# A two-layer hybrid decoder trunk: rotating the stages of each tile across the tile loops of all four phases

## The chip, the cores and the metric

The kernel runs on the eight cores of one Trainium2 chip. Each core computes 4096 of the 2 x 16384 positions, with 256 positions ahead of them that it computes again as a halo, so 4352 columns in all; the cores don't talk to each other. The metric is the device time in microseconds of the slowest core, as the median of the runs.

Five instruction queues run in a core: TensorE (PE: matmuls), ScalarE (ACT: activations and copies), VectorE (DVE: elementwise), GpSimd (POOL: here almost only the weights' DMAs) and SyncE (SP: the activations' DMAs). Each queue is worked through in the order in which the program issued it, and an instruction that waits for a semaphore holds up all behind it on its queue.

## The reference

```python
def reference(x, positions, ...):
    for i in range(DEPTH):                       # DEPTH = 2
        h = rms_norm(x, mix_norm_pre[i])
        if i % 2 == 0:
            m = conv_attn_mixer(h, positions, ...)   # [31-tap conv + LayerNorm + SiLU | sliding-window attention]
        else:
            m = short_conv_mixer(h, ...)             # W_out(B * conv3(C * U)),  B, C, U = split(h @ W_in)
        x = x + rms_norm(m, mix_norm_post[i])
        h = rms_norm(x, ffn_norm_pre[i])
        f = conv_glu_ffn(h, ...)                     # (silu(g) * v) @ W_down,  g, v = split(conv3(h @ W_up))
        x = x + rms_norm(f, ffn_norm_post[i])
    return x
```

The model width is 1024 (8 chunks of 128), the feed-forward width 2816 (22 chunks), and there are 8 query heads, 2 key heads, a head size of 64 and a window of 128.

## The kernel before

Activations lie transposed: 128 channels of a chunk on the partitions, positions along the free axis. Four phases follow each other, each with its weights held in the core's memory for the whole phase: phase 1 is the mixer of layer 0 (convolution and attention), then its feed-forward phase, phase 3 is the mixer of layer 1, then its feed-forward phase. A phase reads x from one array in device memory and writes it to another (`xT` to `xsA` to `xsB` to `xsA` to `outT`). Each phase runs over 17 tiles of up to 256 positions; in the last three phases a tile steps on by 254, since a width-3 convolution needs two positions from the left, and the seventeenth tile is a short one of 34 to 38.

A tile goes through three steps, in all phases:

- **prep** (`prep1` L456, `prep` L683, `prep3` L762): `load_x` (L365) brings 128 x 8 x 256 floats into one of two `xt` buffers; `prenorm` (L371) squares them on ACT (`sq<-xt`), sums them over the channels with eight matmuls against ones (`ps<-sq,ones`, in `rms_rstd` L353), takes Sqrt on ACT and the reciprocal on DVE, and scales to `h` with eight DVE operations. In phase 1, prep also loads the positions and makes sine and cosine from them.
- **the body**, called A here. Phase 1: the value, key and query projections with rotary embedding (DVE, `rope` L513), the scores and their Exp; then four gates, a 31-tap convolution as 124 matmuls, the product with the values, four reciprocals on DVE, and a LayerNorm. Feed-forward: 22 pairs of projections, each with two copies on ACT, the convolution on DVE, Silu on ACT and a product on DVE into `actc`. Phase 3: eight chunks with gate products into `ybm`.
- **the end**, called B here: `out_proj_norm_residual` (L380) runs 64 or 176 matmuls into four PSUM banks, ACT squares the banks, eight matmuls sum them, and after Sqrt and reciprocal 16 DVE operations add the scaled result into `xt`; `store_x` (L407) writes `xt` out.

What sets the order is the program's order: each helper (`MM` L289, `ACT` L293, `TT` L303, `STT` L313, `DMA` L286) appends an instruction to its engine's queue, and the waits follow from the buffers that it reads and writes. A buffer of a ring (`Rot` L177) can be written again when its last readers are through. Rings that matter here: `xt` 2, `h` 2, `sq` 1, `stat` 4, `tmp` 3, `actc` 22, `ybm` 8. The loop issues, for tile i: A(i), prep(i+1), B(i), store(i). So the load of tile i+1 stands behind store(i-1) on SP, and takes the `xt` buffer that tile i-1 had.

Of the kernel before, what the change touches and what calls it, by code (L numbers as in the profile page):

```python
# [191 lines left out]
def build_program(debug=False, nphase=4, maxtiles=None, stage=99):  # L192
# [50 lines left out]
    with ExitStack() as es:  # L243
# [97 lines left out]
        stat_rot = Rot(sb, "stat", 4, [128, NT], F32)  # L341
        tmp_rot = Rot(sb, "tmp", 3, [128, NT], F32)
# [64 lines left out]
        def store_x(xt, xb, dst_v, dst_key, s, n, wlo, dst_off=0):  # L407
            wr = dblocks(dst_key, wlo, s + n - wlo) if dst_key else []
            DMA("sp", dst_v[:, :, wlo - dst_off:s + n - dst_off], xt[:, :, wlo - s:n], reads=[xb], writes=wr)

# [45 lines left out]
        def prep1(ti):  # L456
# [28 lines left out]
            return xt, xb, h, hb, Cf, Cfb, Sf, Sfb  # L485

        nxt1 = prep1(0) if ntiles1 > 0 else None
        for ti in range(ntiles1):
            try:
                s, n = ti * NT, NT  # L490
                xt, xb, h, hb, Cf, Cfb, Sf, Sfb = nxt1
                chk(2)

                def proj_into(bk, half, off):
                    for c in range(8):
                        MM(psum[bk][:, half * 256:half * 256 + n], w1in(c, off, 128), h[:, c, 0:n], c == 0, c == 7,
                           [hb, win_b[c]], [pbufs[bk]])

                chk(3)
                bk = palloc()  # L500
                for b in range(NB):
                    for c in range(8):
                        MM(psum[bk][:, b * 128:(b + 1) * 128], h[:, c, b * 128:(b + 1) * 128], w1in(c, 2560, 128),
                           c == 0, c == 7, [hb, win_b[c]], [pbufs[bk]])
                for b in range(NB):
                    for g in range(2):
                        COPY("act", vlo[g][:, (b + 1) * 128:(b + 1) * 128 + 64],
                             psum[bk][:, b * 128 + g * 64:b * 128 + g * 64 + 64], [pbufs[bk]], [b_v[g]])
                        COPY("act", vhi[g][:, (b + 1) * 128 + 64:(b + 2) * 128],
                             psum[bk][:, b * 128 + g * 64:b * 128 + g * 64 + 64], [pbufs[bk]], [b_v[g]])  # L510
                pfree(bk)

                def rope(off_x, off_r, out_ap, out_buf):  # L513
                    bk = palloc()
                    proj_into(bk, 0, off_x)
                    proj_into(bk, 1, off_r)
                    t1, t1b = tmp_rot.next()
                    TT("dve", t1[:, 0:n], psum[bk][:, 0:n], Cf[:, 0:n], ALU.mult, [pbufs[bk], Cfb], [t1b])
                    t2, t2b = tmp_rot.next()
                    TT("dve", t2[:, 0:n], psum[bk][:, 256:256 + n], Sf[:, 0:n], ALU.mult, [pbufs[bk], Sfb], [t2b])  # L520
                    pfree(bk)
                    TT("dve", out_ap, t1[:, 0:n], t2[:, 0:n], ALU.add, [t1b, t2b], [out_buf])

                chk(4)
                for g in range(2):
                    rope(2048 + g * 128, 2304 + g * 128, krot[g][:, 128:128 + n], b_krot[g])
                qr_t = []
                for cq in range(4):
                    qt, qb = qrot_rot.next()
                    rope(1024 + cq * 128, 1536 + cq * 128, qt[:, 0:n], qb)  # L530
                    qr_t.append((qt, qb))
                chk(5)
                pTs = {}
                for g in range(2):
                    for b in range(NB):
                        gblk = ti * NB + b
                        for half in range(2):
                            bk = palloc()
                            msk = mask_af if gblk == HALO // 128 else mask_a
                            MM(psum[bk][:, :], ident, msk, True, False, [b_cst], [pbufs[bk]])  # L540
                            for kb in range(2):
                                kcol = (b + kb) * 128
                                for ii in range(2):
                                    qt, qb = qr_t[2 * g + ii]
                                    col = (kb * 2 + ii) * 128
                                    MM(psum[bk][:, col:col + 128], krot[g][half * 64:(half + 1) * 64, kcol:kcol + 128],
                                       qt[half * 64:(half + 1) * 64, b * 128:(b + 1) * 128], False, kb == 1 and ii == 1,
                                       [b_krot[g], qb], [pbufs[bk]])
                            p_t, p_b = pT_rot.next()
                            ACT(p_t[:, :], psum[bk][:, :], AF.Exp, [pbufs[bk]], [p_b], scale=0.125)  # L550
                            pfree(bk)
                            pTs[(g, b, half)] = (p_t, p_b)
                chk(6)
                for c in range(4):
                    bk = palloc()
                    proj_into(bk, 0, 512 + c * 128)
                    proj_into(bk, 1, c * 128)
                    tg, tgb = tg_rot.next()
                    ACT(tg[:, 0:n], psum[bk][:, 0:n], AF.Tanh, [pbufs[bk]], [tgb], scale=0.5)
                    STT(abuf[c][:, 30:30 + n], tg[:, 0:n], 1.0, psum[bk][:, 256:256 + n], ALU.add, ALU.mult,  # L560
                        [tgb, pbufs[bk]], [b_abuf[c]])
                    pfree(bk)
                acs = []
                for cp in range(2):
                    bk = palloc()
                    for hf in range(2):
                        c = 2 * cp + hf
                        for j in range(31):
                            col = DIAG + (c * 31 + j) * 128
                            MM(psum[bk][:, hf * 256:hf * 256 + n], WA1[:, col:col + 128], abuf[c][:, j:j + n], j == 0, j == 30,  # L570
                               [b_diag, b_abuf[c]], [pbufs[bk]])
                    for hf in range(2):
                        c = 2 * cp + hf
                        src = psum[bk][:, hf * 256:hf * 256 + n]
                        ac, acb_ = ac_rot.next()
                        ACT(ac[:, 0:n], src, AF.Identity, [pbufs[bk], b_small], [acb_], bias=sc(SC_CB + c))
                        s2, s2b = sq2_rot.next()
                        ACT(s2[:, 0:n], src, AF.Square, [pbufs[bk], b_small], [s2b], bias=sc(SC_CB + c))
                        a16, a16b = acb_rot.next()
# [70 lines left out]
                if ti + 1 < ntiles1:  # L650
                    nxt1 = prep1(ti + 1)
# [272 lines left out]
```

How the kernel before makes its waits and increments, by code:

```python
            def run(e, eng):  # L127
                waited = {}
                for op in q[e]:
                    need = {}
                    for d in op.deps:
                        if d.is_dma:
                            k, v = ("d",) + d.dsem, d.dcount
                        else:
                            k, v = ("c", d.eng), d.ms
                        if need.get(k, 0) < v:
                            need[k] = v
                    for k, v in need.items():
                        if waited.get(k, 0) >= v:
                            continue
                        waited[k] = v
                        s = csem[k[1]] if k[0] == "c" else dsem[(k[1], k[2])]
                        eng.wait_ge(s, v)
                    ins = op.fn(eng)
                    if op.is_dma:
                        ins.then_inc(dsem[op.dsem], 16)
                    elif op.used:
                        ins.then_inc(csem[e], 1)
                if e == "sp":
                    for key, op in dma_last.items():
                        if waited.get(("d",) + key, 0) < op.dcount:
                            eng.wait_ge(dsem[key], op.dcount)
```

## Time and profile before

| | |
|---|---|
| median of the runs shown | 5436.35 us (2 runs, 5408.86 to 5463.85) |
| time of the profiled execution | 5332.32 us |
| its span on the slowest core | 5330.8 us (cores 5302.1 to 5330.8) |
| PE busy | 3580.4 us, 67% |
| DVE busy | 3172.8 us, 60% |
| ACT busy | 2255.7 us, 42% |
| chain that ended last, by engine | PE 57%, DVE 21%, ACT 9%, issue 9%, DMA 3% |
| DMA | 196.04 MB, mean 37 GB/s |

The phases are seen in the stores: the first goes out at 175.97 us, the feed-forward phases begin to store at 1726.94 and 4010.27, phase 3 at 3151.78. The last store of phase 1 is issued at 1552.31, 174.6 us ahead of the next phase's first, which is twice the step between stores: the weights are loaded there. Busy shares are means over stages; where an engine stands still in a tile is seen only in the timeline.

### The profile page before, as it was taken

To read this page: it belongs to the slowest core of one execution; us is meant where nothing else is said; L and a number is where in the kernel's file an instruction comes from. 1 tells how busy PE (TensorE), PEld (TensorE's weight loads), DVE (VectorE), ACT (ScalarE), POOL (GpSimd) and SP (SyncE) were. 2 spreads that over 40 slices of the span, in tenths; PEclk is the share of its full clock that TensorE was granted. 3 is DMA by queue.
4 is the path that set the end of the run, shared out by engine and by line. 5 is a ranking of instruction groups with operands and counts; after the bars stand their busy time and mean duration, and the time that the engine had idled before them with its cause. 6 is when DMAs were issued, how large, how long until landed. Compare 5 with 4: busy or idle time off the path is not lost.

```text
span 5330.8 us, 91642 instructions; the slowest of 8 cores (5302.1 to 5330.8 us)
## 1 busy us (share of the span) xinstructions
PE 3580.4 (67%) x31484; PEld 3002.5 (56%) x31484; DVE 3172.8 (60%) x7235; ACT 2255.7 (42%) x4594; POOL 53.9 (1%) x112
## 2 busy tenths in 40 slices
PE   3676766767646686867667457777457767686866
PEld 3564545545435575756656446666446666575755
DVE  4535454444525767667676546666447676767766
ACT  1323333333314655556564422222236564655555
POOL 1000000000000000000000000000000000000000
PEclk9677877778767898989888678888769888898987
DMA  4010100101035010101010142221361011010101
GB/s 80 18 34 18 34 31 21 35 18 34 18 71 98 27 33 17 33 17 33 17 33 26 29 78 49 49 48 47 65 112 33 17 33 25 25 33 17 33 17 19
DMA packets 157884, 196.04 MB, mean 37 GB/s; under 512 B 10096, under 2 KB 145520, under 8 KB 155376
## 3 DMA queue, kind: packets, MB, share of 16 engines
q1 hardware_dynamic: 144032, 139.28, 10.8%
q0 software_dynamic: 13392, 50.89, 5.7%
q8 instruction: 256, 4.19, 0.3%
q14 instruction: 204, 1.67, 0.1%
HBM read 172.86 MB, written 68.18 MB: 45 GB/s over the span
## 4 chain that ended last, share of the span: by engine, by line
PE 57%; DVE 21%; ACT 9%; issue 9%; DMA 3%; another core or an unknown queue 1%; DVEq 1%; ACTq 0%; POOL 0%; SPq 0%; POOLq 0%
PE ps L290 57%; DVE yy L315 8%; ACT sq L300 3%; DVE actc L304 3%; DVE stat L323 3%; ACT ya L300 3%; DVE tmp L315 2%; DVE xt L304 1%; DVE tmp L304 1%; DMA xt<-xsB 1%; DMA xt<-xsA 1%; DMA WAF<-wup 1%; DVEq L143 1%; ACT L300 1%
## 5 line engine op out<-in xcount | busy, mean ns | idle before, releaser
L290 PE MATMUL ps<-h,WAF 128*128 128x256 bf16 (+2 forms) x11968 | 1291.7, 269 | 149.9 <-DMA WAF<-wup 70.7
L290 PEld LDWEIGHTS ps<-h,WAF 128*128 128x128 bf16 x11968 | 1122.0, 99 | 315.0 <-issue 183.5
L290 PE MATMUL ps<-sq,ones 128*128 128x256 bf16 (+3 forms) x1156 | 200.9, 332 | 1449.3 <-ACT sq L300 1449.3
L290 PEld LDWEIGHTS ps<-sq,ones 128*128 128x128 bf16 x1156 | 121.9, 116 | 1512.8 <-issue 1482.6
L323 DVE RECIPROCAL stat<-stat 128x256 f32<-128x256 f32 (+1 forms) x204 | 348.2, 1707 | 1042.7 <-ACT stat L300 1042.7
L315 DVE SCALAR_TENSOR_TENSOR yy<-ub,smallt,yy 128x254 f32<-128x254 f32 (+2 forms) x1496 | 702.0, 469 | 161.6 <-DVE yy L315 7.4
L300 ACT ACTIVATE ya<-ps,smallt 128x254 f32<-128x254 f32 (+2 forms) x1496 | 691.0, 462 | 166.8 <-DVE yy L315 2.8
L315 DVE SCALAR_TENSOR_TENSOR yy<-ub,smallt,ya 128x254 f32<-128x254 f32 (+2 forms) x1496 | 691.8, 462 | 86.6 <-ACT ya L300 86.5
L290 PE MATMUL ps<-h,WA 128*128 128x256 bf16 (+1 forms) x5984 | 692.1, 278 | 39.4 <-DVE tmp L315 29.3
L290 PE MATMUL ps<-actc,WAF 128*128 128x254 bf16 (+2 forms) x5984 | 669.3, 276 | 15.7 <-DVE actc L304 13.9
L290 PEld LDWEIGHTS ps<-h,WA 128*128 128x128 bf16 x5984 | 583.0, 101 | 140.6 <-issue 59.5
L290 PEld LDWEIGHTS ps<-actc,WAF 128*128 128x128 bf16 x5984 | 585.7, 102 | 98.6 <-issue 17.1
L300 ACT ACTIVATE ub<-ps 128x512 f32<-128x512 f32 (+2 forms) x748 | 419.7, 561 | 134.7 <-PE ps L290 134.1
L300 ACT ACTIVATE sq<-ps 128x508 bf16<-128x508 f32 (+4 forms) x272 | 157.4, 579 | 730.9 <-PE ps L290 730.9
L300 ACT ACT_TABLE_LOAD x139 | 178.3, 1283 | 670.1 <-PE ps L290 319.7
L300 ACT ACTIVATE sg<-yy 128x254 f32<-128x254 f32 (+2 forms) x748 | 300.8, 402 | 176.7 <-DVE yy L315 174.2
L304 DVE TENSOR_TENSOR actc<-sg,yy 128x254 bf16<-128x254 f32 (+2 forms) x748 | 299.2, 403 | 1.8 <-ACT sg L300 0.5
L315 DVE SCALAR_TENSOR_TENSOR h<-xt,smallt,stat 128x256 bf16<-128x256 f32 (+3 forms) x544 | 257.9, 474 | 61.2 <-DVE stat L323 7.4
L304 DVE TENSOR_TENSOR xt<-tmp,xt 128x254 f32<-128x254 f32 (+4 forms) x544 | 225.1, 414 | 57.7 <-DVE tmp L315 1.4
L315 DVE SCALAR_TENSOR_TENSOR tmp<-ps,smallt,stat 128x254 f32<-128x254 f32 (+4 forms) x544 | 254.0, 467 | 7.1
L290 PE MATMUL ps<-abuf,WA 128*128 128x256 bf16 x2108 | 244.8, 280 | 0.0
L290 PEld LDWEIGHTS ps<-abuf,WA 128*128 128x128 bf16 x2108 | 210.2, 100 | 31.7
(84 smaller groups left out, 2373.5 us busy)
## 6 DMA issues: line engine op xcount, KB each, us to landing
xt<-xsA SPq DMA_DIRECT2D x32, 1024.0 KB, 6.2
WAF<-wup POOLq DMA_DIRECT2D x16, 1408.0 KB, 48.6
xt<-xT SPq DMA_DIRECT2D x17, 1024.0 KB, 6.5
xsA<-xt SPq DMA_DIRECT2D x17, 1024.0 KB, 4.6
xt<-xsB SPq DMA_DIRECT2D x16, 1024.0 KB, 6.5
xsB<-xt SPq DMA_DIRECT2D x16, 1016.0 KB, 7.4
xsA<-xt SPq DMA_DIRECT2D x16, 1016.0 KB, 7.3
outT<-xt SPq DMA_DIRECT2D x16, 1016.0 KB, 9.7
```

What stands on the lines that cost most here:

```text
L143: eng.wait_ge(s, v)
L290: return S.add("pe", lambda e, o=out, l=lhsT, r=rhs, a=start, b=stop: e.matmul(o, lhsT=l, rhs=r, start=a, stop=b), reads, writes)
L300: return e.activation(out=o, in_=i, func=f, **kw)
L304: return S.add(eng, lambda e, o=out, a=in0, b=in1, p=op: e.tensor_tensor(out=o, in0=a, in1=b, op=p), reads, writes)
L315: e.scalar_tensor_tensor(out=o, in0=a, scalar=s, in1=b, op0=p0, op1=p1), reads, writes)
L323: return S.add("dve", lambda e, o=out, i=in_: e.reciprocal(out=o, in_=i), reads, writes)
```

## The change

A helper, `run_pipeline`, takes the place of the four tile loops. The body A is cut into two functions. In phase 1, A1 is the value, key and query projections, rotary embedding, scores and Exp, and A2 the gates, convolution, attention product and LayerNorm. In the feed-forward phases A1 is pairs 0 to 10 and A2 pairs 11 to 21 with the last product; in phase 3 they are chunks 0 to 3 and 4 to 7. The instructions of a tile stay the same; their order between tiles changes, and four rings change their size. `xt` stays at two buffers and `h` at two.

```diff
-        stat_rot = Rot(sb, "stat", 4, [128, NT], F32)
-        tmp_rot = Rot(sb, "tmp", 3, [128, NT], F32)
+        stat_rot = Rot(sb, "stat", 3, [128, NT], F32)
+        tmp_rot = Rot(sb, "tmp", 2, [128, NT], F32)
...
+        def run_pipeline(nt, prep, A1, A2, Bst):
+            if nt == 0:
+                return
+            st = {0: prep(0)}
+            A1(0, st[0])
+            A2(0, st[0])
+            if nt > 1:
+                st[1] = prep(1)
+            for i in range(nt):
+                if i + 1 < nt:
+                    A1(i + 1, st[i + 1])
+                Bst(i, st[i])
+                del st[i]
+                if i + 2 < nt:
+                    st[i + 2] = prep(i + 2)
+                if i + 1 < nt:
+                    A2(i + 1, st[i + 1])
...
-                if ti + 1 < ntiles1:
-                    nxt1 = prep1(ti + 1)
...
+        run_pipeline(ntiles1, prep1, p1_A1, p1_A2, p1_B)
...
-            act_rot = Rot(sb, "actc%d_" % layer, 22, [128, NT], BF16)
+            act_rot = Rot(sb, "actc%d_" % layer, 33, [128, NT], BF16)
...
-                finish(pend)
-                if idx + 1 < len(tiles):
-                    nxt = prep(*tiles[idx + 1])
...
+            def f_A1(i, st):
+                pairs(st, 0, 11)
+
+            def f_A2(i, st):
+                pairs(st, 11, 22)
+                finish(st)
+
+            def f_B(i, st):
...
+            run_pipeline(len(tiles), prep, f_A1, f_A2, f_B)
...
-            yb_rot = Rot(sb, "ybm", 8, [128, NT], BF16)
+            yb_rot = Rot(sb, "ybm", 12, [128, NT], BF16)
...
+            run_pipeline(len(tiles), prep3, lambda i, st: chunks3(st, 0, 4), lambda i, st: chunks3(st, 4, 8), p3_B)
```

PE's queue in phase 3, between two tiles, before. `ybm,WA` are the 64 matmuls of B, `sq,ones` with 254 columns the sums of B, with 256 columns those of prep, and `h,WA` the body (192 matmuls for eight chunks).

```order
L290 MATMUL ps<-sq,ones 128x256 x8
L290 MATMUL ps<-ybm,WA 128x254 x64
L290 MATMUL ps<-sq,ones 128x254 x8
L290 MATMUL ps<-h,WA 128x256 x192
L290 MATMUL ps<-sq,ones 128x256 x8
```

The same place in the changed kernel:

```order
L290 MATMUL ps<-ybm,WA 128x254 x64
L290 MATMUL ps<-sq,ones 128x254 x8
L290 MATMUL ps<-sq,ones 128x256 x8
L290 MATMUL ps<-h,WA 128x256 x192
L290 MATMUL ps<-ybm,WA 128x254 x64
```

The sums of prep moved from ahead of B(i) to behind the sums of B(i), and they are now those of tile i+2. The 192 matmuls behind them are A2(i+1) and A1(i+2).

ACT's queue in the first feed-forward phase before, from the last Silu of a tile (`sg`) to the first copy of the next pair (`ub`). `sq<-xt` is the Square of prep, `sq<-ps` those of B, `stat` the Sqrt of each. In brackets are the semaphores waited for; `d_sp` ones count DMAs issued by SP.

```order
L300 ACTIVATE sg_1<-yy_5 128x254 [waits c_dve]
L300 ACTIVATE sq<-xt 128x2048 [waits d_sp7]
L300 ACTIVATE stat<-ps,smallt 128x256 [waits c_pe]
L300 ACTIVATE sq<-ps 128x2x254 [waits c_pe,c_act]
L300 ACTIVATE sq<-ps 128x2x254 [waits c_act,c_pe] x2
L300 ACTIVATE sq<-ps 128x2x254 [waits c_pe,c_act]
L300 ACTIVATE stat<-ps,smallt 128x254 [waits c_pe]
L300 ACTIVATE ub_2<-ps 128x512 [waits c_pe]
```

The same place in the changed kernel, where the Silu ahead is that of pair 9 in A1(i+1), and the copy behind is that of the first pair of A2(i+1):

```order
L300 ACTIVATE sg_2<-yy_5 128x254 [waits c_dve]
L300 ACTIVATE sq<-ps 128x2x254 [waits c_pe]
L300 ACTIVATE sq<-ps 128x2x254 [waits c_pe,c_act]
L300 ACTIVATE sq<-ps 128x2x254 [waits c_act,c_pe] x2
L300 ACTIVATE stat<-ps,smallt 128x254 [waits c_pe]
L300 ACTIVATE sq<-xt 128x2048 [waits c_act,d_sp9]
L300 ACTIVATE stat<-ps,smallt 128x256 [waits c_pe]
L300 ACTIVATE ub_1<-ps 128x512 [waits c_pe]
```

Prep's Square and Sqrt moved behind those of B, and ahead of all of A2(i+1).

SP's queue in the first feed-forward phase of the changed kernel; the instructions stand in the same order as before, and each load waits for the store ahead of it:

```order
L287 DMA xsB<-xt 128x8x254 [waits c_dve,d_sp10]
L287 DMA xt<-xsA 128x8x256 [waits d_sp10]
L287 DMA xsB<-xt 128x8x254 [waits d_sp0,c_dve]
L287 DMA xt<-xsA 128x8x256 [waits d_sp0,d_sp1]
```

Nothing moved within this queue; the store is that of tile i and the load that of tile i+2, in both kernels.

## Rows read from the trace of the kernel before

**Rows 1.** Stage windows, one per phase: busy us (instructions) per engine, PEclk, DMA share, GB/s

```profile
175.97:1473.22 1297.25, 878.74 (x7386) 692.89 (x7384) 623.61 (x1321) 420.62 (x795) 0.00 (x0) 0.78 0.08 27
1726.94:3006.20 1279.26, 921.08 (x8177) 798.66 (x8175) 895.47 (x2041) 717.62 (x1455) 0.00 (x0) 0.88 0.10 25
3151.78:3814.33 662.55, 485.27 (x4091) 406.75 (x4089) 413.17 (x871) 169.99 (x345) 0.00 (x0) 0.88 0.20 47
4010.27:5289.24 1278.97, 924.27 (x8178) 800.39 (x8177) 896.15 (x2041) 717.35 (x1455) 0.00 (x0) 0.88 0.12 25
```

**Rows 2.** Timeline of PE, first feed-forward phase, one tile: start, us, instructions, [idle before <-releaser]

```profile
1949.32 1.87 PE L290 MATMUL ps<-sq,ones 128*128 128x256 bf16 x8 [21.15 <-ACT sq L300]
1950.98 20.38 PE L290 MATMUL ps<-actc,WAF 128*128 128x254 bf16 x176
...
1973.11 27.13 PE L290 MATMUL ps<-h,WAF 128*128 128x256 bf16 x247
```

**Rows 3.** Timeline of ACT, same tile

```profile
1947.28 1.89 ACT L300 ACTIVATE sq<-xt 128x2048 bf16<-128x2048 f32 x1
1951.27 1.28 ACT L300 ACT_TABLE_LOAD   x1 [2.09 <-PE ps L290]
```

**Rows 4.** Timeline of DVE, same tile

```profile
1947.77 0.75 DVE L304 TENSOR_TENSOR actc<-sg,yy 128x254 bf16<-128x254 f32 x2
1953.14 1.75 DVE L323 RECIPROCAL stat<-stat 128x256 f32<-128x256 f32 x1 [4.62 <-ACT stat L300]
1955.41 4.61 DVE L315 SCALAR_TENSOR_TENSOR h<-xt,smallt,stat 128x256 bf16<-128x256 f32 x8 [0.53 <-DVE stat L323]
1973.95 1.74 DVE L323 RECIPROCAL stat<-stat 128x254 f32<-128x254 f32 x1 [13.92 <-ACT stat L300]
...
1983.16 0.48 DVE L315 SCALAR_TENSOR_TENSOR yy<-ub,smallt,ya 128x254 f32<-128x254 f32 x1
```

**Rows 5.** Timeline of PE, phase 1

```profile
804.14 8.27 PE L290 MATMUL ps<-h,WA 128*128 128x256 bf16 x64
...
854.13 1.87 PE L290 MATMUL ps<-sq,ones 128*128 128x256 bf16 x8 [23.69 <-ACT sq L300]
855.79 8.06 PE L290 MATMUL ps<-mix,WA 128*128 128x256 bf16 x64
...
889.83 8.10 PE L290 MATMUL ps<-h,WA 128*128 128x256 bf16 x64
```

**Rows 6.** Timeline of SP, first feed-forward phase, before that tile

```profile
1898.15 0.36 SPq L287 DMA_DIRECT2D xsB<-xt  x1
1904.56 0.36 SPq L287 DMA_DIRECT2D xt<-xsA  x1
```

**Rows 7.** DMA issues: queue, count, KB each, median us from issue to landing

```profile
xt<-xsA SPq DMA_DIRECT2D x32, 1024.0 KB, 6.2
...
xsA<-xt SPq DMA_DIRECT2D x17, 1024.0 KB, 4.6
xt<-xsB SPq DMA_DIRECT2D x16, 1024.0 KB, 6.5
xsB<-xt SPq DMA_DIRECT2D x16, 1016.0 KB, 7.4
xsA<-xt SPq DMA_DIRECT2D x16, 1016.0 KB, 7.3
outT<-xt SPq DMA_DIRECT2D x16, 1016.0 KB, 9.7
```

**Rows 8.** Timeline of DVE, phase 3, first and last chunk operations of a tile

```profile
3461.93 0.42 DVE L304 TENSOR_TENSOR cu<-ps,usb 128x256 f32<-128x256 f32 x1
...
3483.89 0.42 DVE L304 TENSOR_TENSOR ybm<-ps,yy 128x254 bf16<-128x254 f32 x1
```

**Rows 9.** Timeline of DVE, phase 1

```profile
847.36 0.28 DVE L320 CAST rt<-posi 128x256 f32<-128x256 int32 x1
...
875.71 0.95 DVE L304 TENSOR_TENSOR tmp<-ps,cs 128x256 f32<-128x256 f32 x2
```

More of the change, by code:

```diff
@@ new lines, in p1_B @@
+        def p1_B(ti, st):
+            s, n, xt, xb = st['s'], st['n'], st['xt'], st['xb']
+            mixk = st['mixk']
+            kch = [(mixk[k][0][:, 0:n], mixk[k][1], wout_b[k]) for k in range(8)]
+            out_proj_norm_residual(kch, lambda k, m: WA1[:, W1OUT + k * D + m * 128: W1OUT + k * D + (m + 1) * 128],
+                                   xt, xb, n, 0, SC_GAIN + (1 * 2 + 0) * 8, s)
+            store_x(xt, xb, xsA_v, "xsA", s, n, s)
+        run_pipeline(ntiles1, prep1, p1_A1, p1_A2, p1_B)
@@ L681, in ffn_phase, with prep, finish, pairs @@
                 s += NT - 2
-            def prep(s, n):
+            def prep(i):
+                s, n = tiles[i]
                 xt, xb = load_x(src_v, src_key, s, n)
                 h, hb = prenorm(xt, xb, n, SC_GAIN + (2 * 2 + layer) * 8)
-                return xt, xb, h, hb
-            nxt = prep(*tiles[0])
-            for idx, (s, n) in enumerate(tiles):
-                xt, xb, h, hb = nxt
-                acts = []
-                def finish(p):
-                    yg, ygb, yv, yvb = p
-                    sg, sgb = sg_rot.next()
-                    ACT(sg[:, 2:n], yg[:, 2:n], AF.Silu, [ygb], [sgb])
-                    at, atb = act_rot.next()
-                    TT("dve", at[:, 2:n], sg[:, 2:n], yv[:, 2:n], ALU.mult, [sgb, yvb], [atb])
-                    acts.append((at, atb))
-                pend = None
-                for j in range(22):
+                return dict(s=s, n=n, xt=xt, xb=xb, h=h, hb=hb, acts=[], pend=None)
+            def finish(st):
+                n = st['n']
+                yg, ygb, yv, yvb = st['pend']
+                sg, sgb = sg_rot.next()
+                ACT(sg[:, 2:n], yg[:, 2:n], AF.Silu, [ygb], [sgb])
+                at, atb = act_rot.next()
+                TT("dve", at[:, 2:n], sg[:, 2:n], yv[:, 2:n], ALU.mult, [sgb, yvb], [atb])
+                st['acts'].append((at, atb))
+                st['pend'] = None
+            def pairs(st, j0, j1):
+                n, h, hb = st['n'], st['h'], st['hb']
+                for j in range(j0, j1):
                     bk = palloc()
@@ L760, in build_program, with prep3, chunks3 @@
                 s += NT - 2
-            def prep3(s, n):
+            def prep3(i):
+                s, n = tiles[i]
                 xt, xb = load_x(xsB_v, "xsB", s, n)
                 h, hb = prenorm(xt, xb, n, SC_GAIN + (0 * 2 + 1) * 8)
-                return xt, xb, h, hb
-            nxt = prep3(*tiles[0])
-            for idx, (s, n) in enumerate(tiles):
-                xt, xb, h, hb = nxt
+                return dict(s=s, n=n, xt=xt, xb=xb, h=h, hb=hb, ybs=[])
+            def chunks3(st, c0, c1):
+                n, h, hb = st['n'], st['h'], st['hb']
                 def proj3(bk, half, off):
@@ L774, in proj3 @@
                            h[:, c, 0:n], c == 0, c == 7, [hb, w3in_b[c]], [pbufs[bk]])
-                ybs = []
-                for c in range(8):
+                for c in range(c0, c1):
                     bk = palloc()
@@ L797, in build_program, with p3_B @@
                     pfree(bk)
-                    ybs.append((yb_, ybb))
-                if idx + 1 < len(tiles):
-                    nxt = prep3(*tiles[idx + 1])
+                    st['ybs'].append((yb_, ybb))
+            def p3_B(i, st):
+                s, n, xt, xb, ybs = st['s'], st['n'], st['xt'], st['xb'], st['ybs']
                 kch = [(ybs[k][0][:, 2:n], ybs[k][1], w3out_b[k]) for k in range(8)]
```

325 lines of the change are left out of this document (157 added, 168 removed).

## The prediction

> **What bounds the kernel now.** I read the stage windows first, one for each of the four phases, from its first tile store to its sixteenth, fifteen cycles each [rows 1]. The mean cycle is 1297.25/15 = 86.5 us in phase 1, 85.3 in both feed-forward phases, and 662.55/15 = 44.2 in phase 3. No engine is full in any of them: in the first feed-forward phase PE is busy 921 of 1279 us and DVE 895. So each cycle is work of PE and DVE plus stalls, and the question is which stalls.
>
> One feed-forward tile shows them. PE sits idle 21.15 us before the eight matmuls that sum the next tile's squares, ended by ACT's Square [rows 2]. That Square starts when the tile's last pair leaves ACT [rows 3], and DVE works on the pairs until 1948.52 [rows 4]: DVE needs 50.6 us for the 22 pairs (worked out below), PE 22 x 16 x 0.110 = 38.7 [rows 2], so DVE sets the pace there and PE's idle time costs little. Then DVE itself idles, 4.62 us for Square, sum and Sqrt, and 13.92 us while PE runs the down projection [rows 4]. These 18.5 us per tile are what a rotation could fill. Phase 1 has the like: PE idles 23.69 us before the same eight matmuls [rows 5].
>
> The load of the next tile is no part of any stall: it is issued 6.4 us after the store of the previous tile, at 1904.56 [rows 6], and its Square starts only at 1947.28 [rows 3].
>
> **The change, part by part.** Between two tiles PE now gets A1(i+1), B(i), the sums of B(i), the sums of prep(i+2), A2(i+1). Two waits go: B(i) finds its inputs finished, since A1(i+1) stands ahead of it, and DVE works on A1(i+1) while PE does B(i). One wait comes. Prep(i+2) loads into the xt buffer that store(i) still reads: two buffers, and the prefetch now runs two tiles ahead. So Square of tile i+2 waits for the residual of tile i on DVE, the store, and the load. ACT queues all of A2(i+1) behind that Square, PE queues it behind the eight sums, and DVE behind the reciprocal. All three engines stop for a DMA round trip in every cycle, 15 times in a phase (tiles 2 to 16).
>
> I count a new cycle from the end of prep's eight sums, first the feed-forward phase:
> - Sum to reciprocal takes 1951.19 to 1953.14 = 1.95 us [rows 2, 4], with a table load of 1.28 [rows 3]. The load moves to B's Sqrt, since that now comes first: 0.67.
> - Reciprocal and h: 1953.14 to 1960.02 = 6.88 [rows 4]. Sum 7.6.
> - The 22 pairs on DVE. One cycle before, they began at 1983.16 - 85.28 = 1897.88, and they end at 1948.52: 50.6 [rows 1, 4]. The hand-over from A2 to A1, where the last Silu is not covered, has no row; it costs 0 to 1.9 us (0.67 below, a Square's 1.89 above [rows 3]); I take 1, since a Silu and one copy are nearer to the lower end. Sum 59.2.
> - PE in that time: 352 matmuls at 27.13/247 = 0.110 are 38.7, the 176 of B 19.3 to 20.4 [rows 2], and 2 for a slow start (0 to 4; the eight sums after the idle time take 1.87 us, 0.23 each, twice the 0.110): 60.5. So B is just about hidden under DVE's pairs, and its end decides.
> - B's end to its reciprocal 1971.36 to 1973.95 = 2.6 [rows 2, 4], plus the table load: 3.9, sum 64.4. Reciprocal and 16 residual operations to 1983.16: 9.2, sum 73.6.
> - Store 7.4, load 6.2 [rows 7]: 87.2. The order on SP is the same as before, and there the load was issued 6.4 us after the store [rows 6], so the two add.
> - Square to the end of the sums 1947.28 to 1951.19 = 3.9 [rows 2, 3]: **91.1 against 85.3, +5.8**. In the second feed-forward phase the store takes 9.7 [rows 7]: +8.1.
>
> The stall moved from PE waiting for DVE (cheap, DVE was the pace) to everybody waiting for 73.6 to 91.1.
>
> Phase 3: 7.6 again; eight chunks on DVE 3461.93 to 3484.31 = 22.4 [rows 8], sum 30; on PE 192 matmuls (21.1), a slow start (2) and B's 64 (8.06 for 64 of the same shape [rows 5]): 31.2; I take 31.5. Then 2.6 (no table changes here), 9.2, store 7.3, load 6.5, 3.9: 61.0 against 44.2, **+16.8**. There is less work here to stand against a chain of the same length.
>
> Phase 1: gates start to the end of the LayerNorm on DVE 804.14 to 847.36 = 43.2 [rows 5, 9]. The gates start slow, and their writes to abuf stand behind h on DVE (2 together), and two tmp buffers for three let each chunk wait for the Silu before (1): 46.2. Rope to the last score 875.71 to 889.83 = 14.1 [rows 5, 9], and 1 for the smaller ring: 61.3. In the old order PE did the rope projections while DVE did the residual; now DVE does the LayerNorm first and the scores wait for it. B 8.06 [rows 5], 69.4; to the reciprocal 3.9, residual 9.2, sum 82.5; store 4.6, load 6.5 [rows 7], 0.5 for the positions' load behind it: 94.1. Angles to the sums 847.36 to 854.13 = 6.8 [rows 5, 9], one more table load 1.28 (Sin now follows Sqrt, not Silu), sums 1.87: 104.0 against 86.5, **+17.5**.
>
> The smaller stat ring costs nothing that I see: its writers wait for reads done a step earlier. In the residual two tmp buffers are enough, as each pair of operations follows the other on DVE. The larger act and ybm rings only hold the tile kept longer. Each phase's start gains one A1 ahead of its first B and its end loses one; I set that to 0 (within 30 us over a phase, about the stretch of one A1).
>
> Sum: 15 x (17.5 + 5.8 + 16.8 + 8.1) = 15 x 48.2 = **+723 us**. Against the profiled execution's 5332.32 that is 6055. The median shown, 5436.35, stands 104 us above it; with that it is 6159, and I give **6160**.
>
> **A rule that speaks against this.** The rows say that a transfer costs nothing as long as its buffer is free early, as the load at 1904.56 was [rows 6]. The Trainium skill (Trainium Kernel Development and Optimization, Best Practices) advises double buffering so that DMA overlaps compute; by that the two xt buffers would go on hiding the load, and the time would be that of the first rival. No row here shows a load behind its own buffer's store with work queued behind it.
>
> **The rivals.**
> - Faster, or the same: the round trip stays hidden. Take store and load out of my cycles (13.6, 15.9, 13.8 and 11.6 us): -7.8, -7.8, +3.0, +5.9, in all 15 x -6.7 = -100, or 5336 on the median's scale. For it: the rotation does fill DVE's 18.5 us. Against it: the load's wait for the store is in the queue of SP. It decides where the mean round trip falls under (54.9 - 48.2)/4 = 1.7 us; the shortest of the four, phase 1, is 4.6 + 6.5 [rows 7].
> - Much slower: PE idles some 27 us before A2 (64 to 91 in the sum), and comes back at half pace. In the rows it idles 21 us and then runs 176 matmuls at 0.116 against 0.110 [rows 2], so it recovers within a few us. If 4 us more per cycle were lost, it would be 60 x 4 = +240: 6400. The Trainium skill (TensorE: Matmul & The Clock Gate, HAM oscillation) describes a kernel whose matmul groups each restart at the lower clock after a DMA wait; that speaks for this one.
> - Less slow: in the feed-forward phases the pairs on DVE cover B and the hand-over fully and the DMAs land at their quickest, so that these two gain what they lose: 15 x 34.3 = +515, 5950. For it: a gap of only 6 and 8 us.
>
> **How the numbers follow.** My forecast has a chance of 0.80, the hidden round trip 0.04, the slow clock 0.08, the even feed-forward phases 0.08. The bounds: DMA +-2 us a cycle (120), slow start +-2 in three phases (90), median against profile 0 to 104. The range reaches to 5950 and 6350. Faster by over 2% (about what a measurement of this kernel can tell from no change) 0.03, within it 0.03, slower 0.94.
>
> **What would show it.** The page should have the eight sums idle before them by some 27 us a tile, released by ACT's Square, and the Square by the DMA into xt. DVE's 13.92 us before B's reciprocal should shrink below 6. Store-to-store cycles should be near 104, 91, 61 and 93. It is wrong if the load is issued before the store lands, if cycles of the feed-forward phases shrink, or if PE works in the round trip.

## The result, and the profile after

The changed kernel is slower: it takes 1.101 times as long as before (95% interval 1.096 to 1.106). The median over its eleven runs is 6172.32 us against 5403.26 us over ten runs of before; both contain executions in which one die ran at a lower clock, which alone brings the changed kernel's median near the forecast, and the ratio and all that follows use the others (5834.07 to 5881.10 us against 5309.45 to 5315.36). The profiled execution took 5881.37 us against 5332.32, which is +549. The forecast was +723 on that basis and 6160 us on the scale of the runs shown. So the direction was right, and the size was too large: the measured time lies below the range of 5950 to 6350.

The stage windows of the changed kernel, from the first store of a phase to its sixteenth as in [rows 1], show where the time went:

```profile
196.88:1739.10 1542.22, 868.20 (x7444) 689.99 (x7444) 632.21 (x1321) 479.87 (x843) 0.00 (x0) 0.75 0.07 23
2001.98:3297.12 1295.14, 917.79 (x8272) 803.70 (x8273) 885.28 (x2041) 709.59 (x1463) 0.00 (x0) 0.85 0.08 25
3446.64:4280.94 834.30, 474.42 (x4168) 407.74 (x4169) 409.58 (x871) 169.26 (x346) 0.00 (x0) 0.77 0.13 37
4497.20:5852.39 1355.19, 914.10 (x8273) 801.81 (x8274) 885.43 (x2041) 710.02 (x1463) 0.00 (x0) 0.83 0.11 24
```

| phase | cycle before | cycle after | difference | forecast of it |
|---|---|---|---|---|
| 1 | 86.5 | 102.8 | +16.3 | +17.5 |
| first feed-forward | 85.3 | 86.3 | +1.1 | +5.8 |
| 3 | 44.2 | 55.6 | +11.4 | +16.8 |
| second feed-forward | 85.3 | 90.3 | +5.1 | +8.1 |

(Means over 15 cycles, from the first number of each row.) The differences add up to 33.9 us, and 15 x 33.9 = 509 of the 549. The other 40 lie at the phases' starts and ends. PE's and DVE's busy times hardly moved (PE 868 against 879 in phase 1, DVE 410 against 413 in phase 3), so what grew there is idle time. ACT's grew in phase 1, from 420.62 to 479.87 [rows 1]: the Sines, B's Sqrt and the gates' Tanh now each need a table load of 1.28 us, three more a tile.

The waits view says for what. Its columns are: who waited for whom, us in total, times, the longest. Before, ACT's Square waited for a load only at the starts of phases, three times in all (view of before):

```profile
PE ps L290 <- ACT sq L300: 1449.3, 136, 68.3
ACT sq L300 <- DMA xt<-xsA: 81.9, 2, 55.1
ACT sq L300 <- DMA xt<-xsB: 50.9, 1, 50.9
```

DVE's wait for the Sqrt (`stat`) was 1042.7. In the changed kernel the Square waits for the load in nearly every tile of three phases, and in phase 1 DVE waits for the positions:

```profile
PE ps L290 <- ACT sq L300: 1917.3, 136, 67.6
DVE stat L323 <- ACT stat L300: 1578.0, 153, 49.8
ACT sq L300 <- DMA xt<-xsA: 748.4, 32, 54.6
ACT sq L300 <- DMA xt<-xsB: 356.2, 16, 49.0
DVE rt L320 <- DMA posi<-posr: 164.9, 15, 11.7
```

On the chain that ended last, DMA went from 3% to 14%:

```profile
PE 55%; DVE 17%; DMA 14%; ACT 7%; issue 5%; another core or an unknown queue 1%; DVEq 1%; SPq 0%; ACTq 0%; POOL 0%; POOLq 0%
```

One cycle of the first feed-forward phase, to be laid beside [rows 2, 3, 4 and 6]. First PE's timeline (start, us, instructions, idle before and what ended it):

```profile
2538.38 1.87 PE L290 MATMUL ps<-sq,ones 128*128 128x256 bf16 x8 [23.47 <-ACT sq L300]
2540.04 39.84 PE L290 MATMUL ps<-h,WAF 128*128 128x256 bf16 x352
2579.72 19.23 PE L290 MATMUL ps<-actc,WAF 128*128 128x254 bf16 x176
2599.84 1.03 PE L290 MATMUL ps<-sq,ones 128*128 128x254 bf16 x8 [0.89 <-ACT sq L300]
2625.55 1.86 PE L290 MATMUL ps<-sq,ones 128*128 128x256 bf16 x8 [24.68 <-ACT sq L300]
```

DVE's, with B's reciprocal and the next one:

```profile
2540.92 1.75 DVE L323 RECIPROCAL stat<-stat 128x256 f32<-128x256 f32 x1 [14.77 <-ACT stat L300]
...
2602.82 1.74 DVE L323 RECIPROCAL stat<-stat 128x254 f32<-128x254 f32 x1 [4.71 <-ACT stat L300]
```

SP's, and ACT's Square of the tile that SP loads:

```profile
2612.19 0.36 SPq L287 DMA_DIRECT2D xsB<-xt  x1
2618.03 0.36 SPq L287 DMA_DIRECT2D xt<-xsA  x1
```

```profile
2600.95 1.28 ACT L300 ACT_TABLE_LOAD   x1 [1.25 <-PE ps L290]
...
2623.50 1.91 ACT L300 ACTIVATE sq<-xt 128x2048 bf16<-128x2048 f32 x1 [20.78 <-DMA xt<-xsA]
```

PE works from 2538.38 to 2600.87 without a wait over 0.9 us, and then stands still for 24.68 us: the residual on DVE to 2612.1, the store to 2618, the load to 2623.5, Square to 2625.4. DVE's old wait of 13.92 us ahead of B's reciprocal [rows 4] shrank to 4.71, as the rotation meant it to; in its place stands one of 14.77 for the round trip, which nothing covers. The load's issue waits for the store (2612.19, 2618.03); the Square starts 5.5 us behind the load's issue, where before it started 42.7 us behind it [rows 3, 6].

In phase 1 two more waits appear. PE's timeline there:

```profile
1040.90 1.87 PE L290 MATMUL ps<-sq,ones 128*128 128x256 bf16 x8 [30.56 <-ACT sq L300]
...
1093.40 0.26 PE L290 MATMUL ps<-qrot,krot 64*128 64x128 bf16 x1 [11.87 <-DVE qrot L304]
```

and DVE's and ACT's, at the start of the angles:

```profile
1032.49 0.29 DVE L320 CAST rt<-posi 128x256 f32<-128x256 int32 x1 [10.86 <-DMA posi<-posr]
```

```profile
1036.34 1.28 ACT L300 ACT_TABLE_LOAD   x1 [24.15 <-DVE rt L310]
```

The scores wait 11.87 us for the rotary embedding, which DVE reaches only after the LayerNorm (the like wait in the kernel before is 2.93 us), and the angles begin only when x and the positions have come. ACT loads its table for Sin behind that wait.

### The profile page after: what moved, and what is told of

Read it like the earlier page. It is cut to its first block, busy times and chain, and to the rows that moved or that the text cites. A ratio compares the mean times of both kernels' runs of the same rounds, so it can differ in the third digit from the quotient of the medians.

```text
span 5879.8 us, 91480 instructions; the slowest of 8 cores (5823.1 to 5879.8 us)
## 1 busy us (share of the span) xinstructions
PE 3520.7 (60%) x31484; PEld 2991.7 (51%) x31484; DVE 3185.8 (54%) x7235; ACT 2316.9 (39%) x4645; POOL 53.9 (1%) x112
## 4 chain that ended last, share of the span: by engine, by line
PE 55%; DVE 17%; DMA 14%; ACT 7%; issue 5%; another core or an unknown queue 1%; DVEq 1%; SPq 0%; ACTq 0%; POOL 0%; POOLq 0%
PE ps L290 55%; DVE tmp L315 4%; DVE xt L304 4%; DMA xt<-xsA 3%; DVE stat L323 3%; ACT sq L300 3%; DMA xsA<-xt 3%; DMA outT<-xt 2%; ACT L300 2%; DMA posi<-posr 1%; DMA xsB<-xt 1%; DMA xt<-xsB 1%; DVE h L315 1%; DVE tmp L304 1%
## 5 line engine op out<-in xcount | busy, mean ns | idle before, releaser
L290 PE MATMUL ps<-h,WAF 128*128 128x256 bf16 (+2 forms) x11968 | 1306.8, 273 | 133.4 <-DMA WAF<-wup 69.9
L290 PEld LDWEIGHTS ps<-h,WAF 128*128 128x128 bf16 x11968 | 1147.1, 100 | 293.6 <-issue 140.6
L290 PE MATMUL ps<-actc,WAF 128*128 128x254 bf16 (+2 forms) x5984 | 632.8, 268 | 19.0 <-DVE actc L304 16.1
L290 PEld LDWEIGHTS ps<-actc,WAF 128*128 128x128 bf16 x5984 | 564.1, 99 | 83.6 <-issue 22.1
L300 ACT ACTIVATE sq<-xt 128x2048 bf16<-128x2048 f32 (+1 forms) x68 | 125.1, 1840 | 1104.5 <-DMA xt<-xsA 748.4
```

The costliest lines, as they stand in the source:

```text
L290: return S.add("pe", lambda e, o=out, l=lhsT, r=rhs, a=start, b=stop: e.matmul(o, lhsT=l, rhs=r, start=a, stop=b), reads, writes)
L300: return e.activation(out=o, in_=i, func=f, **kw)
```

## The experiments

The theory: the round trip through the two `xt` buffers, queued ahead of other work on ACT, PE and DVE, is the loss. The rivals left were the slow start of PE, the smaller rings, the new order inside phase 1, and, for the sizes, DMA landing times that depend on what else runs. "Cycle" below is the median step between the stores of a phase on SP's timeline; unless said otherwise the other phases stayed as in the changed kernel.

| kernel | phase 1 | feed-forward 1 | phase 3 | feed-forward 2 | profiled execution, us |
|---|---|---|---|---|---|
| before | 85.4 | 85.4 | 44.3 | 85.3 | 5332.32 |
| changed | 102.7 | 87.0 | 56.3 | 91.2 | 5881.37 |
| e1, third buffer in phase 3 | 102.5 | 86.1 | **55.4** | 89.9 | 5895.43 |
| e2, and load issued a tile earlier | 102.5 | 86.9 | **40.8** | 88.0 | 5627.19 |
| e3, loads issued twice | 102.7 | **92.6** | **61.4** | 88.0 | 6025.96 |
| e4, prep later in both feed-forward phases | 102.6 | **77.1** | 55.9 | **77.0** | 5487.91 |
| e5, third buffer, earlier load in phase 1 | **92.1** | 86.7 | 56.5 | 88.0 | 5680.42 |
| e6, before with the small rings | **88.6** | 85.4 | 44.4 | 85.3 | 5361.68 |
| e7, an order for each phase | **85.3** | **77.4** | **40.9** | **77.8** | 5021.59 |
| e8, and phase 1 rotated otherwise | **82.0** | 77.5 | 40.9 | 77.7 | 4958.23 |
| e9, and its angles and Square earlier | **71.7** | 77.0 | 41.0 | 77.3 | 4785.45 |

Phases that e1 to e5 left alone repeat within 0.2 us of the changed kernel in phase 1, 0.4 in phase 3 and 0.9 in the first feed-forward phase; the second one reads 88.0 to 91.2 (the section on the reasons says why). The totals of e1 and e2 also hold late cycles of that last phase which took 95 to 101 us, five in e1 and two in e2; that is why e1's total is no lower than the changed kernel's.

**e1: a third `xt` buffer in phase 3.** It takes away the load's wait for the store of the same buffer.

```diff
             yb_rot = Rot(sb, "ybm", 12, [128, NT], BF16)
+            xt_extra = (sb("xt2", [128, 8, NT], F32), mkbuf("xt2"))
+            xt_rot.items.append(xt_extra)
```

> Phase 3 alone gets a third xt buffer; the load of tile i+2 no longer waits for the store of tile i, but still stands behind it on SP. Theory (the round trip of store and load is what the rotated order added): only the store's landing goes, some 5 us, so the cycle of phase 3 falls from 56.3 to about 51, and the other phases keep 102.6, 87.0 and 90.7. Rival (the rotated order itself costs the time, the transfers hide behind work): phase 3 stays at 56.

A miss: the cycle fell by 0.8 us only, twice what this phase varies by itself. SP's timeline of e1 shows the load no longer waiting for the store's landing (0.46 us behind it, where the changed kernel has 4.7 to 7.2):

```profile
3730.38 0.36 SPq L287 DMA_DIRECT2D xsA<-xt  x1
3730.84 0.53 SPq L287 DMA_DIRECT2D xt<-xsB  x1
```

but its DMA rows (queue, count, KB, us to landing) show both taking longer, where the changed kernel has 5.3 and 5.4:

```profile
xt<-xsB SPq DMA_DIRECT2D x16, 1024.0 KB, 10.0
xsA<-xt SPq DMA_DIRECT2D x16, 1016.0 KB, 7.9
```

So the third buffer removed the wait and not its cost: the load is still issued behind the store on SP, both go at once, and the load lands some 10.4 us after the store's issue, where one after the other they took 4.7 + 5.3 = 10.0 at best. The expected 51 us assumed that each would keep its own time. That was wrong.

**e2: and the load of tile i+3 issued right behind store(i).** With three buffers the load can be issued one tile earlier than in e1.

```diff
-                xt, xb = load_x(xsB_v, "xsB", s, n)
...
+                xt, xb = loaded.pop(i)
...
                 store_x(xt, xb, xsA_v, "xsA", s, n, s + 2)
+                fetch3(i + 3)
```

> Phase 3 with a third xt buffer, and the load of tile i+3 issued right behind store(i), so a load is ready a whole cycle before its Square. Theory: store and load both leave the chain, and B hides under DVE's chunks: the cycle of phase 3 falls to 40 to 42, under the 44.2 of the kernel before. Rival (rotation itself costs): it stays above 50. The loads now land while the engines work: if that slows them, they land nearer to the 6.5 us of before than to the 5.3 of the changed kernel.

It came out at 40.8, as expected, and below the 44.3 of before. PE's timeline of e2 has no stop for a transfer left:

```profile
3756.40 1.85 PE L290 MATMUL ps<-sq,ones 128*128 128x254 bf16 x8 [3.61 <-ACT sq L300]
3760.87 1.86 PE L290 MATMUL ps<-sq,ones 128*128 128x256 bf16 x8 [2.62 <-DVE stat L323]
3762.53 12.21 PE L290 MATMUL ps<-h,WA 128*128 128x256 bf16 x96
```

Ahead of prep's sums PE idles 2.62 us, where the changed kernel has 22 to 25 in this phase. 192 + 64 matmuls in the same order, with the same rings: the rotation itself gains 3.5 us a cycle, and 15.5 of the changed kernel's 56.3 are the round trip. The rival that the new order is at a loss by itself in phase 3 (slow restart, rings) falls.

**e3: each load issued twice, first feed-forward phase and phase 3.** If the load's duration lies on the path, a second one adds its own length and nothing else changes.

```diff
             DMA("sp", xt[:, :, 0:n], src_v[:, :, s:s + n], reads=rd, writes=[xb])
+            if twice:
+                DMA("sp", xt[:, :, 0:n], src_v[:, :, s:s + n], reads=rd, writes=[xb])
```

> In the first feed-forward phase and in phase 3 each load of xt is issued twice, the second waiting for the first; the work is the same otherwise. Theory: a second load's landing, 5.3 to 5.5 us, is added to each cycle there: 87.0 to 92.4 and 56.3 to 61.7, and phase 1 and the second feed-forward phase stay at 102.6 and 90.7. Rival (the loads are hidden): 0 everywhere.

Measured 92.6 and 61.4, +5.6 and +5.1, one load's time of 5.3 to 5.4 each. PE's wait ahead of the sums grew with it, from 24.4 to 30.4 us in the median of the first feed-forward phase and from 23.3 to 28.4 in phase 3; one of them:

```profile
2700.67 1.87 PE L290 MATMUL ps<-sq,ones 128*128 128x256 bf16 x8 [31.11 <-ACT sq L300]
```

The load lies on the path with its whole length. In the kernel before the load is issued 42.7 us ahead of its use [rows 3, 6], so the same doubling would have vanished there; that was not run.

**e4: prep(i+2) four pairs ahead of the end of A2(i+1), both feed-forward phases.** Buffers and rings stay as in the changed kernel, two `xt` included. Only what is queued ahead of what changes: seven pairs now stand ahead of the Square and the sums that wait for the load.

The new loop is laid beside the old one here; the comments are added.

```diff
-                if i + 2 < nt:
-                    st[i + 2] = prep(i + 2)
                 if i + 1 < nt:
-                    A2(i + 1, st[i + 1])
+                    A2a(i + 1, st[i + 1])      # pairs 11 to 17
+                if i + 2 < nt:
+                    st[i + 2] = prep(i + 2)
+                if i + 1 < nt:
+                    A2b(i + 1, st[i + 1])      # pairs 18 to 21
```

> In both feed-forward phases prep(i+2) stands in the middle of A2(i+1), behind pair 17, with two xt buffers as before; 7 pairs, 16 us of DVE, now cover the round trip. Theory: the round trip goes off the chain, and the rotation's gain shows: cycles near 76 in both phases (87.0 and 90.7 in the changed kernel, 85.3 before), phase 1 and phase 3 as in the changed kernel. Rival (rotation itself costs): 85 or more.

Measured 77.1 and 77.0, expected 76: 10 and 14 us under the changed kernel and 8 under before. PE's timeline of e4:

```profile
2521.54 1.03 PE L290 MATMUL ps<-sq,ones 128*128 128x254 bf16 x8 [0.89 <-ACT sq L300]
2522.41 12.94 PE L290 MATMUL ps<-h,WAF 128*128 128x256 bf16 x112
2549.07 1.86 PE L290 MATMUL ps<-sq,ones 128*128 128x256 bf16 x8 [13.73 <-ACT sq L300]
```

and SP's:

```profile
2533.90 0.36 SPq L287 DMA_DIRECT2D xsB<-xt  x1
2539.20 0.36 SPq L287 DMA_DIRECT2D xt<-xsA  x1
```

The load still waits 5.3 us for the store of its buffer. It lands at about 2544.5, and the Square starts at 2547.03 with no wait for it, since ACT works on the pairs till then. The round trip is as long as in the changed kernel and no wait for it is left; what PE still idles here (13.73 us) is for DVE and ACT at the pairs. So it is not the two buffers by themselves that lose the time in these phases, but they together with the place in the queues of the work that waits for them.

**e5: third buffer, x and positions fetched ahead, phase 1.** The edit is that of e2, with a third `posi` as well.

> Phase 1 of the changed kernel with a third xt buffer, and x and positions of tile i+3 fetched right behind store(i), so no transfer is on the chain; the other phases as in the changed kernel. Theory: of phase 1's +17 us only the transfers (4.9 + 5.6 + 0.5) go, and the cycle falls from 102.6 to about 91.5, still above the 85.4 of before, since DVE now does the LayerNorm ahead of the rotary embedding and the angles still wait behind the residual. Rival (the transfers are all of it): 85 or less.

Measured 92.1, expected 91.5: 10.6 of the 17.3 us that phase 1 lost are the round trip. The other 6.7 stay, and PE's wait for the rotary embedding stays with them:

```profile
997.23 0.26 PE L290 MATMUL ps<-qrot,krot 64*128 64x128 bf16 x1 [12.16 <-DVE qrot L304]
```

Here, unlike in phase 3, the new order is itself at a loss.

**e6: the order of before with `stat` 3 and `tmp` 2.** The edit is the first two lines of the diff alone.

> The kernel before, with only the two smaller rings (stat 3 for 4, tmp 2 for 3). Theory: phase 1's cycle grows by 1 to 2 us (85.4 to about 87), where each LayerNorm chunk and each rotary step waits for the one before; 85.4, 44.3 and 85.3 in the other phases stay.

Phase 1 went from 85.4 to 88.6 (by means over the cycles 86.5 to 88.3), by the median more than the 1 to 2 us expected, by the mean just within it, and the other phases did not move. So of the 6.7 us that e5 leaves, some 2 to 3 are the rings, if they cost as much in the new order. In the waits views, PE's waits for `qrot` rose from 55.9 to 73.7 us and those for ACT's Square from 1449.3 to 1476.9, 45 us in all over 17 tiles.

**e7: an order for each phase.** Phase 1 runs in the order of before with its four `stat` and three `tmp`, the feed-forward phases as in e4, phase 3 as in e2.

> Each phase in the order that its cycle favours: phase 1 in the old order with rings of 4 and 3, both feed-forward phases with prep inside A2, phase 3 with three xt buffers and loads fetched ahead. Theory: cycles of 85.4, 77, 40.8 and 77, so 15 x (8.4 + 3.5 + 8.3) = 300 us less than before's fast 5312 to 5332: 5020, a ratio near 0.945. Rival (a gain in one phase is given back in another): about 1.

The parts add up: 85.3, 77.4, 40.9 and 77.8, and 5021.59 us, 5.8% under the kernel before in its profiled execution.

**e8: phase 1 rotated by what its queues allow.** On top of e7, prep(i+1) stands between the two halves of the convolution, and the value, key and query projections of tile i+1 with their rotary embedding ahead of B(i).

The conditions for the last tile are left out here and below, and the comments are added.

```diff
+            back = p1_A2(ti, st1[ti])
+            next(back)                          # gates, first half of the convolution
+            st1[ti + 1] = prep1(ti + 1)
+            for _ in back:                      # second half to LayerNorm
+                pass
+            front = p1_A1(ti + 1, st1[ti + 1])
+            next(front)                         # projections, rotary embedding
             p1_B(ti, st1[ti])
```

> As the kernel with three orders, but phase 1 rotated otherwise: prep(i+1) stands between the two halves of the convolution of tile i, where its load has long landed, and the projections with rotary embedding of tile i+1 stand ahead of B(i). Theory: PE's 23.7 us of idle time before prep's sums is filled by 12 us of projections and the wait for Square goes: a cycle of 64 to 70 for 85.4, so 4700 to 4800 in all, a ratio near 0.895. Rival (DVE's LayerNorm and its reciprocals set phase 1's pace): 80 or more.

A miss: 82.0 instead of 64 to 70. PE's timeline of e8 shows one of the two reasons:

```profile
757.04 6.96 PE L290 MATMUL ps<-abuf,WA 128*128 128x256 bf16 x62
774.12 1.86 PE L290 MATMUL ps<-sq,ones 128*128 128x256 bf16 x8 [10.13 <-ACT sq L300]
775.78 8.85 PE L290 MATMUL ps<-abuf,WA 128*128 128x256 bf16 x62
```

It idles 10.13 us ahead of prep's sums, although x's load was issued at 750.84. ACT's timeline says why:

```profile
769.56 1.28 ACT L300 ACT_TABLE_LOAD   x1 [3.30 <-DVE rt L310]
...
772.08 1.89 ACT L300 ACTIVATE sq<-xt 128x2048 bf16<-128x2048 f32 x1
```

The Square stands behind the Sines, these behind the angles on DVE, and the angles behind the casts of the first half's results. It was the change's own mistake over again, on a smaller scale: PE was given a wait in the middle of its own work, for a chain that could have started earlier. (The other reason: four of the eight scores wait for PSUM banks which the residual holds, 1.85 us apart instead of 1.08. It was left as it is.)

**e9: angles and Square ahead of the convolution.** Only the sums and the scaling stay between the halves.

```diff
+            next(back)                          # gates
             st1[ti + 1] = prep1(ti + 1)         # angles and Square
+            next(back)                          # first half of the convolution
+            prep1b(st1[ti + 1])                 # sums, scaling
...
```

> The version with prep(i+1) between the two halves of phase 1's convolution missed its 64 to 70 us: its cycle is 82.0, with TensorE idle for 10.1 us ahead of prep's eight sums, because the angles stand behind the first half's casts on VectorE and Square behind the angles' Sin on ScalarE. This version changes that one thing: angles and Square of tile i+1 are issued ahead of the first convolution half (right behind the gates), only the sums and the scaling stay between the halves. The inputs were loaded a tile earlier, so nothing new is waited for. Theory (the place of angles and Square is what cost the 10 us): the last gate's Tanh ended 0.7 us after the convolution's first half began; from there the angles take 3.4, the Sin table load and the two Sines with Abs 2.5, Square 1.9, so Square ends about 8 to 9 us after the half's start, and the half takes 7.0: an idle time of 1 to 2 us is left, the cycle is 72 to 75, and the kernel 8 x 16 = some 120 us shorter than that version (about 4830). Rival (the scores and the residual, which hold each other up over the PSUM banks, and the LayerNorm's chain on VectorE set the cycle; the idle time is only where it shows): the wait moves to another place and the cycle stays over 79.

Measured 71.7, a little under the 72 to 75 expected, with 2.52 us of idle time left ahead of the sums:

```profile
759.52 1.03 PE L290 MATMUL ps<-sq,ones 128*128 128x256 bf16 x8 [2.52 <-ACT sq L300]
760.39 6.96 PE L290 MATMUL ps<-abuf,WA 128*128 128x256 bf16 x62
```

The cycle fell 10.3 us for a wait 7.6 us shorter. The sums and the second half also got shorter (1.03 and 6.96 us instead of 1.86 and 8.85), as PE had not stood still as long ahead of them (granted clock 1.00 in these sums, 0.50 in those of e8): 2.7 us more. This kernel beats both: 0.902 times the time of before (95% interval 0.890 to 0.914), with the granted clock of phase 1's window at 0.86 where before has 0.78 [rows 1].

## Where the prediction was right, and which of its terms failed

**The mechanism** held. The load waits for the store of its buffer, the Square for the load, and PE, DVE and ACT have everything else queued behind it. The profile shows it (748.4 and 356.2 us of ACT's waits for loads, idle times of PE ahead of the sums with medians of 30.3, 24.4, 23.3 and 28.5 us in the four phases, where some 27 were forecast), e3 shows that the load's length lies on the path, e2 and e5 that the loss goes with the round trip, and e4 that it goes with the place in the queues as well. The forecast's cycles without store and load (first rival) were 77.5 in both feed-forward phases and 92.4 in phase 1; e4 measured 77.1 and 77.0, e5 92.1. For phase 3 they came to 47.2, and e2 went below that, to 40.8: there the Square of the next tile also runs ahead of the residual, which that sum still had in its path. The order of the phases' losses was right too: phases 1 and 3 lose most.

**The step that failed** is the sizing of three terms: the transfers (7.4 and 6.2 us in the first feed-forward phase, measured 5.84 and 5.47), PE's slow start and hand-over (2 us there, measured 1.2; 31.5 for the body and B in phase 3, measured 28.6), and the 104 us added for the runs shown, where before's runs in the ratio stand below the profiled execution and not above it. They follow one by one.

**The sizes**, step by step, from the end of prep's sums, in us:

| step, first feed-forward phase | forecast | measured |
|---|---|---|
| to B's end on PE | 60.5 | 2598.95 - 2540.25 = 58.7 |
| to B's reciprocal | 3.9 | 3.87 |
| reciprocal and residual, to the store | 9.2 | 9.37 |
| store to load issue | 7.4 | 5.84 |
| load to Square | 6.2 | 5.47 |
| Square to the end of the sums | 3.9 | 3.91 |
| sum | 91.1 | 87.2 |

The steps on ACT and DVE, read off the rows of before, came within 0.2 us. Two kinds of term of this sum were too large.

- **The transfers.** The forecast took the medians of [rows 7] over, 7.4 and 6.2 us, as if they belonged to the transfer. After the change they are 5.5 and 5.3. The page's rows of after, to be read beside [rows 7]:

```profile
xt<-xsA SPq DMA_DIRECT2D x32, 1024.0 KB, 5.3
...
xsA<-xt SPq DMA_DIRECT2D x17, 1024.0 KB, 4.8
xt<-xsB SPq DMA_DIRECT2D x16, 1024.0 KB, 5.3
xsB<-xt SPq DMA_DIRECT2D x16, 1016.0 KB, 5.5
xsA<-xt SPq DMA_DIRECT2D x16, 1016.0 KB, 5.4
outT<-xt SPq DMA_DIRECT2D x16, 1016.0 KB, 9.2
```

  In phase 3 the step from the store to the load's issue took 5.7 in the mean (7.3 forecast) and the load's way to the end of the sums 9.4 (10.4), in phase 1 the load with the positions 5.8 (7.0). Over the four phases the transfers make up some 7 of the 14.3 us by which the cycles' sum was too large (48.2 against 33.9). The second feed-forward phase is the cross-check: its store took 9.4 us (9.7 forecast) in the changed kernel with a cycle of 91.2, and 6.3 to 6.6 in e2, e3 and e5, with a cycle of 88.0. The store got shorter by 2.8 to 3.2 us and the cycle by 3.2.
- **Slow start and hand-over on PE.** The 352 matmuls took 39.84 us, which is 1.2 over 352 x 0.110, and the forecast had put 2; B took 19.23, at the low end of its 19.3 to 20.4. In phase 3 the body and B came to 28.6 instead of 31.5, and from there to the reciprocal it took 3.1 instead of 2.6, since ACT squared B's banks one behind the other until 4055.94. Together this is some 6 us of the 14.3; the remaining one is not accounted for.

**The basis** failed as well. The forecast added 104 us, because the runs shown stood that far above the profiled execution. Runs taken later show that the profiled execution (5332.32) was the typical one (5309 to 5315 in the runs of the ratio) and the runs shown were not. 6160 - 104 = 6056 would have been the better number by its own sum; against 5881 it is still 175 too high, 214 from the cycles, less 40 for the phases' starts and ends, which the forecast put at 0 and which do cost (the first store goes out 20.9 us later, and phase 3 hands over 20.3 us later).

**The range** ended at 5950, too high. Each of its three bounds held: the transfers came in just under 2 us a cycle under the forecast (some 110 us over 60 cycles), PE's slow start and hand-over some 2 in three phases, and nothing was to be added to the profiled execution. But all three fell to their low ends together, and 6160 - 120 - 90 - 104 = 5846 is what they add up to. The range had taken its end from the third rival instead, feed-forward phases that come out even (5950); the first of these phases nearly did (+1.1), and in that rival the two other phases had kept their forecast losses.

**The rivals.** The hidden round trip did not come about. The Trainium skill (Trainium Kernel Development and Optimization, Best Practices) advises double buffering so that transfers overlap compute. The trace of the changed kernel does not show that overlap, with two buffers and the load's user first in the queues (24.68 us of idle PE); that of e4 shows it, with the same two buffers (no wait for the load). The price of the slow clock did not come about either. The granted clock of the cycle shown above, in the last round trip, in the eight sums, in the 4.75 us and the 30 us behind them (windows: stretch, its us, busy us of the engines, and PEclk as the third number from the end):

```profile
2531.00:2538.30 7.30, 0.00 (x0) 0.00 (x0) 0.00 (x0) 1.91 (x1) 0.00 (x0) 0.50 0.47 144
2538.38:2540.25 1.87, 1.87 (x9) 1.32 (x10) 0.00 (x0) 0.00 (x0) 0.00 (x0) 0.50 0.00 0
2540.25:2545.00 4.75, 4.75 (x34) 3.83 (x33) 3.59 (x5) 1.99 (x4) 0.00 (x0) 0.75 0.00 0
2545.00:2575.00 30.00, 30.00 (x277) 26.89 (x275) 27.06 (x65) 23.16 (x50) 0.00 (x0) 1.00 0.01 2
```

PE stands idle at 0.50, its lower level of 1.2 GHz, begins its sums there, and is back at the full 2.4 GHz before 2545. That costs the 1.2 us of the table's first step, where the rival wanted 4 more than forecast. The Trainium skill (TensorE: Matmul & The Clock Gate, HAM oscillation) describes a kernel whose matmul groups fall back to the lower clock after each wait for a DMA. The trace agrees with it, once per tile; with 59 us of matmuls behind each restart (39.84 + 19.23) its price is small.

**What remains open.** e5 leaves 6.7 us of phase 1's loss, of which e6 accounts for 2 to 3; the rest goes with the scores' wait for `qrot` and the table loads, and no run took these away alone. On the chain that ended last, a cycle of phase 1 holds five table loads in the changed kernel and in e5 (ahead of B's Sqrt, the Sines, prep's Sqrt, and the LayerNorm's Sqrt and Silu), and two before; three of 1.28 us are 3.8 us, so the rings and the table loads together could be all of the 6.7. That is read off the chain and not shown by a run.

## What to carry to other kernels

When work is moved to another tile, follow the buffer that its first instruction writes back to the last reader, and count how much independent work stands ahead of it on every queue it holds up: in these runs a wait cost what it exceeded that work by. The same two buffers cost 25 us of idle PE with the waiting instructions at the head of the queues, and no wait for the load with seven pairs ahead of them. And the third buffer helped only once the load was also issued earlier (40.8 us a cycle against 55.4); issued right beside the store, it landed no sooner than behind it.

## What the runs showed of the hardware that was not expected

- Two 1 MB transfers issued 0.46 us apart, one out and one in, landed after 7.9 and 10.0 us (e1); the same two one behind the other took 5.4 and 5.3 (the changed kernel and e2). There was next to nothing to gain by letting them overlap.
- How long a store takes is not given by its size and its code alone. The same 1016 KB into `xsB` took 7.4 us in the kernel before and 5.5 in the changed one. It isn't that idle engines leave the memory to the DMA: in phase 3 of e2 and the first feed-forward phase of e4 the transfers land in 5.3 to 5.4 with the engines at work. What goes along with it, from the stores of all cores (medians over a phase, from a store's issue to the load's behind it), is how far apart two neighbouring cores store. Before, cores 0 and 1 store 1.9 us apart and take 6.8 to 10.0 us in the last three phases; core 4 stores 4.7 away from core 5 and takes 5.7 to 6.4, core 5 7.2 to 7.7. In the changed kernel the pairs have drifted 6 to 8 us apart in the middle phases and take 4.7 to 5.8; in the last phase cores 0 and 1 are 1.7 apart again and take 9.4 and 7.6, the others, 5 to 13 apart, 6.2 to 7.3. Two things don't fit: the stores of phase 1 before, 4.6 to 4.9 us at distances of 0.7 to 2.1, and two cores of e9 that aren't neighbours (1 and 5), which in its middle phases store within 0.2 us of each other and take 6.2 to 7.1. No run separated this, and its cause is open.
- In the traces ACT's table load stands behind the wait for the operand of the activation that needs it (1036.34, behind 24.15 us of waiting), and that activation follows at once: so it is in all 190 loads of the changed kernel and all 139 of before. Each of them on a chain of waits costs its full 1.28 us there, however long ACT was idle before it.
